# First-stage memory attention: both heads of a pair in one step, with four probability slots of 256 columns

### What is the reference?

```python
def memory_attention(q_mem, mem, mem_norm, w_mem_kv):
    b, s = q_mem.shape[:2]
    kv = rmsnorm(mem, mem_norm) @ w_mem_kv
    k = kv[..., :MEM_WIDTH].reshape(b, N_MEM, N_MEM_HEADS, HEAD_DIM)
    v = kv[..., MEM_WIDTH:].reshape(b, N_MEM, N_MEM_HEADS, HEAD_DIM)
    q = q_mem.reshape(b, s, N_MEM_HEADS, HEAD_DIM)
    logits = jnp.einsum("bqhd,bkhd->bhqk", q, k).astype(jnp.float32) * (HEAD_DIM ** -0.5)
    p = jax.nn.softmax(logits, axis=-1).astype(v.dtype)
    o = jnp.einsum("bhqk,bkhd->bqhd", p, v)
    return o.reshape(b, s, MEM_WIDTH)
```

### What does the change do?

The helpers for one head at a time (`att_pe`, `att_run`, `att_act`, `att_dve`, and `mem_att` around them) go. `two_pe`, `two_act` and `two_dve` get the probability tiles as arguments, and the first layer's units call them. `pa` becomes four slots of 256 columns, `pta` two of 256, at the same addresses. The blocks and the modulation pieces keep their step numbers.

```diff
-        pa = at("pa", [P, 2, S], F32, 44)
-        pta = at("pta", [P, 2, S], F32, 20)
+        pa = at("pa", [P, 4, MEM], F32, 44)
+        pta = at("pta", [P, 2, MEM], F32, 20)
...
-            def logits(s):
-                h, i = divmod(s, TT)
-                n = nk(i)
-                wait(pe, a["exp"], 8 * it + s - 1)
-                dst = lg[s % 2][:, :n]
-                more = bias(h, i, n)
-                mm = nc.tensor.matmul(dst, q(h, i), k(h, n), start=True, stop=not more)
...
-        def two_pe(pe, a, it, q, k, v, nk, bias, o_free, between, ready=None):
+        def two_pe(pe, a, it, p, pt, q, k, v, nk, bias, o_free, between, ready=None):
...
-        def two_act(act, a, it, nk, behind):
+        def two_act(act, a, it, p, pt, nk, behind):
             def exps(s):
                 n = nk(s // 2)
                 act.wait_ge(a["max"], 8 * it + s + 1)
                 wait(act, a["turn"], 8 * it + s - 3)
-                nc.scalar.activation(pb[:, s % 4, :n], lg[s % 2][:, :n], ACT.Exp, bias=sm[:, 16 + s:17 + s],
+                nc.scalar.activation(p[:, s % 4, :n], lg[s % 2][:, :n], ACT.Exp, bias=sm[:, 16 + s:17 + s],
...
-                att_act(act, att["ma"], u, pa, pta, all_mem, behind=behind(u, (8 + 3 * u, 3), project))
+                two_act(act, att["ma"], u, pa, pta, all_mem, behind(u, (8 + 3 * u, 3), project))
...
-                att_dve(dve, att["ma"], u, pa, all_mem, behind=behind_a)
+                two_dve(dve, att["ma"], u, pa, all_mem, behind_a)
...
-                mem_att(att["ma"], u, "a", qma, pa, pta, (mix_lo, 1) if u else (m_vn, 4), between_a)
+                two_pe(pe, att["ma"], u, pa, pta, lambda h, i: qma[heads(h), u, i * P:(i + 1) * P],
+                       lambda h, n: km["a"][heads(h), u, :n],
+                       lambda h, b: vm["a"][:, b, u * P + h * HD:u * P + h * HD + HD],
+                       all_mem, lambda h, i, n: [], (mix_lo, 1) if u else (m_vn, 4), between_a)
```

More of the change, by code:

```diff
@@ L397, in norm_factor @@
             nc.scalar.activation(dst, dst, ACT.Exp, scale=-0.5).then_inc(s_r, 1)
-        def att_pe(pe, a, it, q, k, v, nk, bias, first=None, o_free=None):
-            def turned(s):
-                h, i = divmod(s, TT)
-                n = nk(i)
[L404 to L419, removed]
-            def logits(s):
-                h, i = divmod(s, TT)
-                n = nk(i)
-                wait(pe, a["exp"], 8 * it + s - 1)
-                dst = lg[s % 2][:, :n]
-                more = bias(h, i, n)
-                mm = nc.tensor.matmul(dst, q(h, i), k(h, n), start=True, stop=not more)
[L428 to L460, removed]
@@ L538, in turned @@
                 for b in range(n // P):
[L539 removed]
+                    mm = nc.tensor.transpose(tb[s % 2][:, b * P:(b + 1) * P], p[:, s % 4, b * P:(b + 1) * P], ident)
                 mm.then_inc(a["turn"], 1)
@@ L550, in values @@
                     for h in range(2):
-                        mm = nc.tensor.matmul(ob[heads(h), i * P:(i + 1) * P], v(h, b), ptb[:, h, b * P:(b + 1) * P],
+                        mm = nc.tensor.matmul(ob[heads(h), i * P:(i + 1) * P], v(h, b), pt[:, h, b * P:(b + 1) * P],
                                               start=(b == 0), stop=(b == last))
@@ L569, in copy, with two_dve @@
                 wait(act, a["pv"], 8 * it + s - 1)
-                nc.scalar.copy(ptb[:, s % 2, :n], tb[s % 2][:, :n]).then_inc(a["copy"], 1)
+                nc.scalar.copy(pt[:, s % 2, :n], tb[s % 2][:, :n]).then_inc(a["copy"], 1)
             act_pairs(exps, copy, behind)
-        def two_dve(dve, a, it, nk, behind):
+        def two_dve(dve, a, it, p, nk, behind):
             def maxs(s):
@@ L922, in behind_b @@
                     behind(u, pair_jobs(u), project)(t)
-                two_act(act, a, it, nk, behind_b)
+                two_act(act, a, it, pb, ptb, nk, behind_b)
                 tile = 6 + u if u < 2 else u - 2
@@ L1292, in _ @@
                 a, it, nk = (att["mb"], u, all_mem) if u < 2 else (att["fx"], u - 2, causal)
-                two_dve(dve, a, it, nk, behind_dve(u, pair_jobs(u), project, split))
+                two_dve(dve, a, it, pb, nk, behind_dve(u, pair_jobs(u), project, split))
                 mix_low(dve, 6 + u if u < 2 else u - 2, MIXB + u, ob[:, :])
@@ L1513, in _ @@
                     ada(n)
-            def mem_att(a, it, L, qm, p, pt, o_free, between=None):
-                lo, tu, va = att_pe(pe, a, it, lambda h, i: qm[heads(h), it, i * P:(i + 1) * P],
-                                    lambda h, n: km[L][heads(h), it, :n],
-                                    lambda h, b: vm[L][:, b, it * P + h * HD:it * P + h * HD + HD],
-                                    all_mem, lambda h, i, n: [], p, o_free)
-                att_run(8, lo, tu, lambda s: va(s, pt), between=between)
             for j, a, e in share(0, 3):
@@ L1619, in _ @@
                 pe.wait_ge(po_free, J0["b_qm"] + u + 1)
-                two_pe(pe, att["mb"], u, lambda h, i: qmr[heads(h), u, i * P:(i + 1) * P],
+                two_pe(pe, att["mb"], u, pb, ptb, lambda h, i: qmr[heads(h), u, i * P:(i + 1) * P],
                        lambda h, n: km["b"][heads(h), u, :n],
@@ L1631, in _ @@
                 pe.wait_ge(po_free, J0["b_pair"] + 3 * it + 2)
-                two_pe(pe, att["fx"], it, lambda h, i: qr[heads(h), r, i * P:(i + 1) * P],
+                two_pe(pe, att["fx"], it, pb, ptb, lambda h, i: qr[heads(h), r, i * P:(i + 1) * P],
                        lambda h, n: kr[heads(h), r, :n],
```

16 lines of the change are left out of this document (1 added, 15 removed).

### Where does the old version spend its time?

One profiled execution on the slowest core, in us unless ns is written; L12 is line 12 of the kernel. 1 busy time (PEld: TensorE's weight loads), 2 busy tenths in 40 slices (PEclk: granted clock), 3 DMA queues, 4 the chain that ended last, 5 costly groups with the idle time before them and its releaser, 6 DMA issues.

```text
span 1604.9 us, 20137 instructions
## 1 busy us (share of the span) xinstructions
PE 1518.8 (95%) x7120; PEld 1176.6 (73%) x7120; DVE 908.9 (57%) x1354; ACT 685.1 (43%) x1096; POOL 108.2 (7%) x127
## 2 busy tenths in 40 slices
PE   5988999999999998999989999999998899999969
PEld 4766777888888886677768888888886666666747
DVE  6567666777774236454445777776333544445542
ACT  6533345444442224443444444444222555556541
POOL 1269300000000000000000000000000010100000
PEclk9989999999999999999999999999999899999989
DMA  6544122322323221111112322323232111111103
GB/s 228 183 158 171 40 78 92 98 98 92 104 101 101 98 80 66 40 53 66 53 41 92 105 92 91 105 91 112 90 101 78 61 53 53 57 62 53 67 27 105
DMA packets 38147, 141.85 MB, mean 88 GB/s; under 512 B 4357, under 2 KB 4613, under 8 KB 38089
## 3 DMA queue, kind: packets, MB, share of 16 engines
q1 hardware_dynamic: 36936, 138.98, 25.6%
q10 hardware_dynamic: 1152, 2.10, 0.3%
HBM read 138.97 MB, written 2.10 MB: 88 GB/s over the span
## 4 chain that ended last, share of the span: by engine, by line
PE 83%; DVE 6%; ACT 6%; issue 3%; DMA 1%; POOL 1%; SPq 0%; ACTq 0%; DVEq 0%
PE ps L303 17%; PE ps L305 16%; PE ps L304 16%; PE ps L319 8%; PE ps L321 7%; PE ps L320 7%; PE ps L481 2%; DVE wl L258 2%; PE ps L551 1%; PE ps L539 1%; ACT wh L252 1%; PE ps L1699 1%; PE ps L1689 1%; POOL aw L766 1%; PE ps L1714 1%
## 5 line engine op out<-in xcount | busy, mean ns | idle before, releaser
L252 ACT CAST wh<-raw 128x1024 fp32r<-128x1024 f32 (+1 forms) x219 | 240.5, 1098 | 329.9 <-PE ps L305 255.0
L258 DVE TENSOR_TENSOR wl<-raw,wh 128x1024 fp32r<-128x1024 f32 (+1 forms) x219 | 282.3, 1289 | 134.8 <-ACT wh L252 134.8
L303 PE MATMUL ps<-xh,wh 128*128 128x512 f32 x728 | 286.4, 393 | 7.1 <-DVE xl L1333 6.3
L304 PE MATMUL ps<-xl,wh 128*128 128x512 f32 x728 | 284.2, 390 | 0.0
L305 PE MATMUL ps<-xh,wl 128*128 128x512 f32 x728 | 284.1, 390 | 0.0
L319 PE MATMUL ps<-xh,wh 128*128 128x512 f32 x448 | 194.7, 435 | 4.5 <-DVE wl L258 4.5
L321 PE MATMUL ps<-xh,wl 128*128 128x512 f32 x448 | 178.7, 399 | 0.0
L320 PE MATMUL ps<-xl,wh 128*128 128x512 f32 x448 | 177.9, 397 | 0.0
L303 PEld LDWEIGHTS ps<-xh,wh 128*128 128x128 f32 x728 | 137.1, 188 | 40.6 <-issue 7.2
L304 PEld LDWEIGHTS ps<-xl,wh 128*128 128x128 f32 x728 | 137.3, 189 | 28.6 <-issue 0.5
L305 PEld LDWEIGHTS ps<-xh,wl 128*128 128x128 f32 x728 | 137.2, 188 | 28.4
(11 more groups left out here) (264 smaller groups left out, 2160.8 us busy)
## 6 DMA issues: line engine op xcount, KB each, us to landing
raw<-w_a_f SPq DMA_DIRECT2D x44, 512.0 KB, 3.3
raw<-w_b_f SPq DMA_DIRECT2D x44, 512.0 KB, 3.2
aw<-w_ada SPq DMA_DIRECT2D x24, 512.0 KB, 5.5
raw<-w_a_f SPq DMA_DIRECT2D x16, 704.0 KB, 4.1
raw<-w_b_f SPq DMA_DIRECT2D x16, 704.0 KB, 4.1
raw<-w_b_pair SPq DMA_DIRECT2D x18, 512.0 KB, 3.3
raw<-w_sb SPq DMA_DIRECT2D x16, 512.0 KB, 3.2
raw<-w_df SPq DMA_DIRECT2D x16, 512.0 KB, 3.3
```

The costliest lines, as they stand in the source:

```text
L252: nc.scalar.copy(wh[:, s, :width], raw[:, s, :width]).then_inc(w_hi, 1)
L258: nc.vector.tensor_tensor(wl[:, s, :width], raw[:, s, :width], wh[:, s, :width].bitcast(F32), ALU.subtract).then_inc(w_lo, 1)
L303: nc.tensor.matmul(dst, a, h(k), start=(k == 0), stop=False)
L304: nc.tensor.matmul(dst, a, l(k), start=False, stop=False)
```

### How long did it take before?

| what | value |
|---|---|
| median of 3 runs | 1606.14 us (1605.56 to 1609.5) |
| profiled execution | 1606.8 us, of which the span of its instructions is 1604.9 us |
| PE, DVE, ACT, POOL busy | 1518.8, 908.9, 685.1, 108.2 us |
| mean granted TensorE clock | 0.981 of full |
| the stretch of the two memory units | 111.3 to 184.6 us of the span |

### What was expected?

POOL's additions, 3.72 us a piece, were taken to set the pace of the two memory units, with PE nearly level. Terms of -2.1, -0.9 and -0.5 make -3.5 us, from 1606.14 to 1602.6; range 1597.5 to 1607.5.

### What happened to the run time?

About level: a run takes 0.24% less time than it did.

The changed kernel takes 1602.84 us, median of 14 runs (1599.84 to 1606.82), against 1606.26 (1603.43 to 1610.34, 14 runs) for the kernel before: a ratio of 0.9976, with an interval of 0.9968 to 0.9985. That is 3.4 us less; 1602.6 was predicted. The profiled execution took 1602.72 us with a span of 1600.8.

A forecast was written before the change was run, and what follows sets the result against it.

The forecast's parts named there:

- PE's saving: PE in the two memory units: a pair costs 1.57 us instead of 3.12, 12.4 us saved over eight pairs.
- POOL holds the pace: Two memory units: POOL's additions set the pace at 3.72 us a piece, PE's mean step being 3.48, then 2.71.
- The rival in which POOL gives way: Two memory units: POOL's piece could cost as little as 2.63 us, the full 12.4 us gained, 1593.7 us; chance 0.13.
- The rival in which the wait only changes its name: Two memory units: DVE's scalings and late pieces still hold the chain, only 0.9 us tail gained, 1605 to 1606; chance 0.17.
- Term 1, the lag: Last modulation piece, 23: PE's lag behind POOL's last sum falls from 2.4 to some 0.3 us, -2.1 us.
- Term 2, the tail: PE's work from the last piece to the gating falls from 6.31 to 5.39 us, -0.9 us.
- Term 3, POOL's two stands: POOL's stands of 1.90 and 1.16 us for DVE's product: taken as -0.5 us, between -3.1 and +1.0.
- the loads' gate: Loads of the modulation pieces: their gate, the `wl` split, stays in the same DVE step, so POOL's stands change little.
- DVE beside POOL: DVE's two scalings of a pair, now side by side: 0 to 0.35 us difference a step, taken as 0.
- The slower rival, the clock: Two memory units: PE's stands, 27% of each step, bring half clock; at share 0.6, 10.5 us lost, 1613.1; chance 0.10.
- the sign: Two memory units: the forecast is wrong if the granted clock falls below 0.85, where it was 0.91 and 0.95.
- From the stretch to the end: All behind the two units, from 184.6 us on, follows one to one, so the whole -3.5 us arrives.

### Why was the prediction right?

**PE's saving.** Right by the rows: 0.63, 0.59 and 0.35 to 0.39 us for a pair.

**POOL holds the pace.** Right for the changed kernel, too strong for the kernel before. The forecast of 3.72 us a piece came as 3.70, PE's waits for POOL "from 0.4 to near 10" as 9.9, and the experiment without the additions turned a gain of 5.5 us of stretch into one of 14.2. The rival in which POOL gives way needed less than 3.4 us a piece and is false. The rival in which the wait only changes its name needed 0.9 to 1 us at the gating; 5.36 came.

For the kernel before I had written that POOL sets the pace and PE is the one with room. The runs do not bear that out. POOL's additions are 5.8% of its chain in the stretch. Without the additions its stretch is 69.38 us, and with two of three 73.96, against 73.33. What held it was PE: 62.9 us of work by the estimate above, 8.5 us of waits (6.5 for the scaling, 0.4 for POOL and 1.6 at the first logits) and the half clock. POOL's chain ran level with it, 2.4 us ahead at the last piece. The sum needed only this second fact. Whatever the kernel before hung on, the changed one could not get ahead of POOL's chain, so it was worth the lag, the tail, and whatever POOL's own chain gained.

**Term 1, the lag.** Predicted -2.1. Measured: 178.32 - 175.88 = 2.44 before, 173.70 - 173.64 = 0.06 after, so -2.38.

**Term 2, the tail.** Predicted -0.9, from 6.31 to 5.39. Measured: 179.27 - 173.70 = 5.57, so -0.74.

**Term 3, POOL's two stands.** This is the term that was mis-sized. I took -0.5 between bounds of -3.1 and +1.0, on the ground that the loads' gate stays. Measured: both stands are gone, -3.06. The pieces cost a little more without them, 62.93 us instead of 40.88 + 18.55 + 2.81 = 62.24, so +0.69, and the first starts 0.13 later: together the last sum comes 175.88 - 173.64 = 2.24 us earlier. I had written that it would fall at 175 to 176. DVE still stands for the late load, and longer, in the changed kernel:

```profile
136.61 1.86 DVE L1040 TENSOR_TENSOR aw<-aw,par 128x1024 f32<-128x1024 f32 x1 [2.70 <-DMA aw<-w_ada]
```

but POOL had pieces in store at that place, so this load was not what made POOL stand at 151.5 and 171.9. DVE's own rows of the kernel before show what came ahead of its products there, first in front of 151.5 and then of 171.9:

```profile
148.71 0.69 DVE L596 TENSOR_TENSOR mixl<-ps,mixh 128x512 fp32r<-128x512 f32 x1 [1.15 <-ACT mixh L592]
...
152.05 1.23 DVE L1118 TENSOR_TENSOR aw<-aw,par 128x1024 f32<-128x1024 f32 x1 [0.58 <-DMA aw<-w_ada]
...
162.15 0.42 DVE L465 TENSOR_REDUCE sm<-ps 128x1 f32<-128x256 f32 x1 [2.29 <-PE ps L427]
...
169.20 0.42 DVE L465 TENSOR_REDUCE sm<-ps 128x1 f32<-128x256 f32 x1 [1.25 <-PE ps L427]
```

At the first place DVE stood for ACT's rounding of unit 0's output, which itself waited for PE's last values, and then for the load of the next piece. At the second its maxima stood for PE's logits. In the changed kernel the same places read

```profile
146.75 0.69 DVE L518 TENSOR_TENSOR mixl<-ps,mixh 128x512 fp32r<-128x512 f32 x1 [0.18 <-ACT mixh L514]
...
162.08 0.76 DVE L499 TENSOR_REDUCE sm<-ps 128x1 f32<-128x256 f32 x2 [0.19 <-PE ps L403]
```

and the product that started at 152.05 starts at 150.62, without a stand. The load of its piece was issued at 144.75 instead of 146.28, so the gate of the loads, which I took as fixed, moved earlier too. In the repeat of the kernel before DVE stood 2.66 us for the same rounding, and POOL 3.72 there. So what held POOL was mostly DVE behind PE's results, which PE with less work delivers earlier. This is read from the rows; no run took one of these waits away alone.

**DVE beside POOL.** I took 0 for the two scalings side by side, with 0 to 0.35 us a step as bounds. DVE's rows by shape, 110 to 178 us, of the changed kernel:

```profile
L1040 DVE TENSOR_TENSOR aw<-aw,par 128x1024 f32<-128x1024 f32 x17 | 29.7, 1752 | 2.7 <-DMA aw<-w_ada 2.7
...
L507 DVE TENSOR_SCALAR pa<-pa,sm 128x256 f32<-128x256 f32 x16 | 9.3, 581 | 0.6
```

The scaling went from a mean of 702 ns to 581, and is 354 in the kernel before without POOL's additions, which shows that it stands for those additions:

```profile
L473 DVE TENSOR_SCALAR pa<-pa,sm 128x256 f32<-128x256 f32 x16 | 5.7, 354 | 0.6
```

The product paid for it, 1389 to 1752 ns; its row of before is

```profile
L1118 DVE TENSOR_TENSOR aw<-aw,par 128x1024 f32<-128x1024 f32 x17 | 23.5, 1389 | 2.1 <-DMA aw<-w_ada 2.1
```

The two together took 23.5 + 11.2 = 34.7 us of DVE before and 29.7 + 9.3 = 39.0 after. That POOL without a stand leaves DVE fewer gaps is my reading of it. It cost nothing, since POOL never stood for DVE in the stretch.

**The slower rival, the clock.** It did not come: 10.2 us at 0.50 in the stretch after and 10.1 before, although PE stood nine times for POOL in it, 9.9 us in all. In the repeats the granted clock of the stretch was 0.95 before and 0.92 after, some 7.4 and 10.8 us at half clock. None is near the 0.85 that I had set as the sign. The Trainium skill ("TensorE: Matmul & The Clock Gate", section "A second HAM failure mode: psum-queue depth-cycling") describes a kernel in which short, frequent stands made the clock swing. Here the clock was half in at most 10.8 us of the stretch. My price for this rival was also wrong. The formula 2.71 (1 + x) holds for x as the share of the work done at half clock. With x as the share of the time, as I wrote, a step takes 2.71 / (1 - x/2), which passes 3.72 at x = 0.54, and x = 0.6 would have cost 17 x 0.15 = 2.6 us and not 10.5.

**From the stretch to the end.** The three terms sum to -3.5 as predicted and to -2.38 - 0.74 - 2.24 = -5.36 as measured, while the medians differ by 3.4 and the profiled spans by 4.1. Where the rest went can be followed in PE's timeline: one and the same matmul of the second layer, before and then after, still lies 5.4 us apart.

```profile
835.86 0.50 PE L319 MATMUL ps<-mixh,wh 128*128 128x512 f32 x1 [1.44 <-DVE mixl L596]
```

```profile
830.44 0.50 PE L319 MATMUL ps<-mixh,wh 128*128 128x512 f32 x1 [1.44 <-DVE mixl L518]
```

Right behind it, from 834.7 to 838.1, the changed kernel ran at half clock and lost 1.6 us. The windows 835 to 845 us, of the kernel before and its repeat, then of the changed kernel and its repeat:

```profile
835.00:845.00 10.00, 7.39 (x31) 5.70 (x32) 6.70 (x9) 4.45 (x7) 0.00 (x0) 1.00 0.31 104
```

```profile
835.00:845.00 10.00, 6.81 (x31) 5.04 (x28) 6.70 (x9) 4.97 (x7) 0.00 (x0) 0.83 0.24 62
```

```profile
835.00:845.00 10.00, 10.00 (x38) 8.01 (x37) 6.14 (x8) 3.49 (x5) 0.00 (x0) 0.84 0.35 111
```

```profile
835.00:845.00 10.00, 10.00 (x44) 8.07 (x43) 6.96 (x9) 3.92 (x6) 0.00 (x0) 1.00 0.42 128
```

The clock (third number from the end) fell once in each kernel and stayed up once in each. So that stretch differs from one execution to the next and is not the change's. The work behind the gating is the same in all the kernels here, and it took 1420.3 and 1420.4 us in the two profiles of the kernel before, 1421.5, 1420.5 and 1420.1 in the three of the changed one (with two slots last), and from 1418.2 to 1424.3 in all of them. By ratios, 5.36 us is 0.33% of the time, just outside the first interval (0.15 to 0.32% faster) and inside the repeat's (0.15 to 0.39%). The median of 1602.84 is close to the forecast in part because a term that was too small met this difference of one to two us, which one half-clock stretch explains in the first profile and which the medians leave open.

### What carries over to other kernels?

Where a side job on a slow engine gates every step, compute both paces per step and the lag of one chain behind the other at the last gate. A saving on the chain that comes last at that gate is then worth the lag, the tail and whatever it makes the other chain gain, and the rest appears as waits under the slow engine's name. This holds whichever of the two the kernel hung on before. Shorten the gate and make the saving together: here two additions instead of three alone gave nothing that can be told from no change, the pairs alone 3.4 us, and both 13.8. Waits named in a profile tell less than the chain does: those of the kernel before named DVE and hardly POOL, and POOL's chain was still only 2.4 us away.

### What did the runs show of the hardware?

- A narrow fp32 matmul (128x128 by one column, two records) costs 0.21 us when five of them follow each other, not the 0.13 from the start of one to the turn behind it.
- POOL's piece of three additions costs 2.63 us where little runs beside it, 3.55 to 3.70 on average in the stretch, and 2.98 with two additions instead of three. Where POOL stood now and then its pieces were cheaper. The repeat of the kernel before, POOL's timeline:

```profile
110.64 39.87 POOL L766 TENSOR_TENSOR aw<-aw 128x512 f32<-128x512 f32 x33 [6.04 <-DVE aw L1118]
154.22 2.72 POOL L766 TENSOR_TENSOR aw<-aw 128x512 f32<-128x512 f32 x3 [3.72 <-DVE aw L1118]
158.10 14.87 POOL L766 TENSOR_TENSOR aw<-aw 128x512 f32<-128x512 f32 x12 [1.16 <-DVE aw L1118]
174.13 2.81 POOL L766 TENSOR_TENSOR aw<-aw 128x512 f32<-128x512 f32 x3 [1.16 <-DVE aw L1118]
```

  Its 17 pieces take 60.27 us, 3.55 each, with stands of 6.04 us, against 62.93 without a stand. So in these profiles a stand of POOL came back in part as cheaper pieces.
- DVE's 128x256 scaling takes 354 ns on average where POOL adds nothing, and 581 to 702 beside POOL's additions. Its 128x1024 product takes 1218 ns without them, and 1389 (before) and 1752 (after the change) beside them.
